# Odd scan: stabilizer rows spread by broadcast loads instead of products, first-seen tiles scaled on ScalarE

**Profiler page.** How to read it: one execution, slowest core, us unless ns; L and a number is a source line. 1 busy time by engine, 2 the same in 40 slices (tenths; PEclk the granted TensorE clock), 3 DMA queues, 4 the chain that set the end, 5 groups by cost and what they waited for, 6 DMA issues and landing times.

```text
span 2332.0 us, 39464 instructions
## 1 busy us (share of the span) xinstructions
PE 2315.6 (99%) x16468; PEld 2236.7 (96%) x16468; DVE 1570.3 (67%) x2385; ACT 949.1 (41%) x1491; POOL 30.6 (1%) x44
## 2 busy tenths in 40 slices
PE   8999999999999999999999999999999999999999
PEld 8999999989789999999999999999999999999999
DVE  6886776658867876776587777676245768467473
ACT  5433423444656523414364243245215355234142
POOL 0000000000001000000010000000000010000000
PEclk9999999999999999999999999999999999999999
DMA  9352544422101344334224344225221012322132
GB/s 301 127 163 96 190 148 145 166 70 64 48 19 55 105 149 140 114 109 156 86 91 157 115 156 152 85 78 173 90 73 46 19 55 73 109 73 91 56 99 73
DMA packets 203194, 251.58 MB, mean 108 GB/s; under 512 B 13106, under 2 KB 180874, under 8 KB 203018
## 3 DMA queue, kind: packets, MB, share of 16 engines
q1 hardware_dynamic: 202594, 248.89, 32.5%
q10 hardware_dynamic: 424, 0.18, 0.0%
HBM read 245.76 MB, written 3.28 MB: 107 GB/s over the span
## 4 chain that ended last, share of the span: by engine, by line
PE 91%; DVE 3%; ACT 2%; DMA 2%; issue 1%; SPq 1%; POOL 0%; DVEq 0%; ACTq 0%
PE banks L1111 80%; PE banks L1264 1%; PE banks L1443 1%; PE banks L1442 1%; PE banks L1441 1%; DMA w_raw<-ffn_w_in 1%; PE banks L1588 1%; PE banks L1600 1%; PE banks L1615 1%; DMA mod_first<-w_mod 1%; SPq L1072 0%; SPq L879 0%; PE banks L1809 0%; DVE w_lo L2658 0%; ACT w_hi L2041 0%
## 5 line engine op out<-in xcount | busy, mean ns | idle before, releaser
L1111 PE MATMUL banks<-b_hi,w_hi 128*128 128x320 f32 x2496 | 775.8, 311 | 2.9 <-DVE b_lo L2833 1.2
L1111 PE MATMUL banks<-b_hi,w_lo 128*128 128x320 f32 x2496 | 771.2, 309 | 0.0
L1111 PE MATMUL banks<-b_lo,w_hi 128*128 128x320 f32 x2496 | 771.2, 309 | 0.0
L1111 PEld LDWEIGHTS banks<-b_hi,w_hi 128*128 128x128 f32 x2496 | 468.5, 188 | 15.8 <-issue 9.6
L2041 ACT ACTIVATE w_hi<-w_raw 128x1024 fp32r<-128x1024 f32 x296 | 310.4, 1056 | 403.2 <-PE banks L1111 228.9
L1111 PEld LDWEIGHTS banks<-b_lo,w_hi 128*128 128x128 f32 x2496 | 468.6, 188 | 0.0
L1111 PEld LDWEIGHTS banks<-b_hi,w_lo 128*128 128x128 f32 x2496 | 468.6, 188 | 0.0
L2658 DVE TENSOR_TENSOR w_lo<-w_raw,w_hi 128x1024 fp32r<-128x1024 f32 x296 | 361.4, 1223 | 152.1 <-ACT w_hi L2041 150.6
L1111 PE MATMUL banks<-hid_hi,w_hi 128*128 128x320 f32 x1664 | 400.1, 311 | 0.5 <-DVE hid_lo L2962 0.5
L1111 PE MATMUL banks<-hid_lo,w_hi 128*128 128x320 f32 x1664 | 396.2, 309 | 0.0
L1111 PE MATMUL banks<-hid_hi,w_lo 128*128 128x320 f32 x1664 | 396.2, 309 | 0.0
(11 more groups left out here) (343 smaller groups left out, 2409.6 us busy)
## 6 DMA issues: line engine op xcount, KB each, us to landing
w_raw<-ffn_w_in SPq DMA_DIRECT2D x176, 512.0 KB, 4.8
mod_grain<-w_mod SPq DMA_DIRECT2D x78, 512.0 KB, 6.0
w_raw<-ffn_w_out SPq DMA_DIRECT2D x64, 512.0 KB, 4.4
last_grain<-w_mod SPq DMA_DIRECT2D x40, 512.0 KB, 5.2
w_raw<-ffn_w_out SPq DMA_DIRECT2D x32, 384.0 KB, 3.6
w_raw<-w_in_odd SPq DMA_DIRECT2D x20, 512.0 KB, 4.7
mod_first<-w_mod SPq DMA_DIRECT2D x6, 1024.0 KB, 11.8
w_raw<-w_in_even SPq DMA_DIRECT2D x12, 512.0 KB, 5.8
```

The lines of the kernel that those rows point to most:

```text
L1111: ins = pe.matmul(o, w3[w], v3[v][cols], start=first and i == 0, stop=last and i == 2, skip_group_check=onto_read)
```

**Old kernel.**

- time, median of 3: 2334.97 us
- span of the profiled execution: 2332.0 us
- PE busy in the span: 2315.6 us (99%)
- DVE / ACT busy in the span: 1570.3 us (67%) / 949.1 us (41%)
- stretch 1778 to 1799 us: PE 20.63, DVE 16.84, ACT 15.36 of 21.00 us
- stretch 1799 to 1837 us: PE 37.50, DVE 34.51, ACT 15.62 of 38.00 us
- granted TensorE clock, both stretches: 1.00

**Task.**

```python
m_t = jnp.maximum(log_inter, jnp.max(log_d, axis=-1))
w_intra = jnp.exp(log_d - m_t[..., None])
w_prev = jnp.exp(log_inter - m_t)
a = w_intra * jnp.einsum('bthd,bshd->bhts', qc, kc)
num = (jnp.einsum('bhts,bshe->bthe', a, vc)
       + w_prev.transpose(0, 2, 1)[..., None] * jnp.einsum('bhed,bthd->bthe', C, qc))
den = a.sum(-1) + w_prev * jnp.einsum('bhd,bthd->bht', n, qc)
denom = jnp.maximum(jnp.abs(den), jnp.exp(-m_t)).transpose(0, 2, 1)[..., None]
hc = num / denom
...
C_new = w_p[..., None, None] * C + jnp.einsum('bhs,bshe,bshd->bhed', w_s, vc, kc)
```

**Patch.** The rows of m (64 rows of 128) are stored once to a tensor in HBM, and each group's four rows (2 KB) are loaded from there onto all 128 partitions, 256 KB, into a buffer of `w_prev`. There are four such buffers in place of three. ScalarE's exponential later overwrites the rows in place. The load of group n from 4 on waits for the scores and the state update of group n - 4. Its place in the queue of transfers is between the weight loads of the output projection, and the state's stores come behind the last of these loads.

Numerators use two bank pairs in turn (a third for the last group). ScalarE scales the tile of a first-seen group; VectorE scales and adds that of a second-seen group. For groups 4 and 9 VectorE adds the mask for all four heads in one operation, and ScalarE's exponential, in four operations, takes the gate as its bias; the other groups keep the old form.

```diff
-        w_prev = place("w_prev", [P, SETS, CH, P], at=a0 + 6144)
+        PREV_SETS = SETS + 1
+        w_prev_most = place("w_prev_most", [P, SETS, CH, P], at=a0 + 6144)
+        w_prev_last = place("w_prev_last", [P, CH, P], at=hl + 2048)
+        w_prev = [w_prev_most[:, c] for c in range(SETS)] + [w_prev_last[:, :, :]]
+        m_all = nc.dram_tensor("m_all", (GR, P), F32, kind="Internal").ap()
...
+        def nd_pair(n):
+
+            return 1 if n == NG - 1 else 2 if n % 2 == 0 else 0
...
+        WHOLE_EXPONENTS = [n >= SETS and SEEN[n - SETS] for n in range(NG)]
+
+        def wait_for_m(eng, n):
+
+            c = n % PREV_SETS
+            eng.wait_ge(block_in[c], BLOCK_LOADS[c] + 16 * (n // PREV_SETS + 1))
...
-                for i in range(4):
+                def load_m(n):
+
+                    t, d = GROUPS[n]
+                    if n >= PREV_SETS:
+                        sp.wait_ge(a_ready, n - PREV_SETS + 1)
+                        sp.wait_ge(st_taken, n - PREV_SETS + 1)
+                    r = row_of(t, d)
+                    sp.dma_start(w_prev[n % PREV_SETS].rearrange("p h t -> p (h t)"),
+                                 m_all[r:r + CH, :].rearrange("h t -> (h t)").partition_broadcast(P))\
+                        .then_inc(block_in[n % PREV_SETS], 16)
+
+                for i in range(2):
                     load_mix(OU + 10 + i, wo, KT, slice(256 * i, 256 * (i + 1)))
+                sp.wait_ge(gate_dve, 6)
+                sp.dma_start(m_all[:, :], m_rows[:, 0, :]).then_inc(rows_out, 16)
+                sp.wait_ge(rows_out, 16)
+                sp.wait_ge(w_used, OU + 9 + 1)
+                for n in range(PREV_SETS):
+                    load_m(n)
+                load_mix(OU + 12, wo, KT, slice(512, 768))
+                load_m(PREV_SETS)
+                load_mix(OU + 13, wo, KT, slice(768, 1024))
+                for n in range(PREV_SETS + 1, NG):
+                    load_m(n)
...
-                def bcast(n):
...
                     if n == 0:
                         pe.wait_ge(four_lo, 3)
+                    elif n == 1:
+                        pe.wait_ge(k_kept_act, 4)
+                        pe.wait_ge(k_kept_dve, 3)
                     elif n < NG - 1:
-                        pe.wait_ge(h_done, n)
+                        pe.wait_ge(h_done, n - 1)
...
-                    if n + SETS < NG:
-                        bcast(n + SETS)
                     states(n)
...
+                pe.wait_ge(h_done, NG - 2)
                 first_out_pair(OU + 10, range(CH, KT), range(CH), last_turns, lambda k: pe.wait_ge(c_lo, k + 1))
...
-                    act.activation(w_intra[:, c, :, :], w_intra[:, c, :, :], ACT.Exp, scale=-1.0).then_inc(intra_done, 1)
+                    if WHOLE_EXPONENTS[n]:
+                        for h in range(CH):
+                            r = row_of(t, d, h)
+                            tile = w_intra[:, n % SETS, h, :]
+                            ins = act.activation(tile, tile, ACT.Exp, scale=-1.0, bias=ab[:, 0, r:r + 1])
+                    else:
+                        tile = w_intra[:, n % SETS, :, :]
+                        ins = act.activation(tile, tile, ACT.Exp, scale=-1.0)
+                    ins.then_inc(intra_done, 1)
                     for h in range(CH):
                         r = row_of(t, d, h)
-                        ins = act.activation(w_prev[:, c, h, :], bank[BCAST_BANK[c]][:, h * P:(h + 1) * P], ACT.Exp, scale=-1.0,
-                                             bias=m_start[:, r:r + 1])
+                        tile = w_prev[n % PREV_SETS][:, h, :]
+                        ins = act.activation(tile, tile, ACT.Exp, scale=-1.0, bias=m_start[:, r:r + 1])
...
+                def finish_first(n):
+
+                    t, _ = GROUPS[n]
+                    act.wait_ge(den_ready, n + 1)
+                    if n > 0:
+                        act.wait_ge(h_done, n)
+                    for h in range(CH):
+                        ins = act.activation(h_tok[:, t, h, :], nd_of(n, h)[:, 0:P], ACT.Copy, scale=den[:, n % 2, h:h + 1])
+                    ins.then_inc(h_done, 1)
...
-                for n in range(SETS, NG):
-                    weights(n)
-                    values(n)
-                act.wait_ge(state_stored, 16 * 4)
+                for n in range(NG):
+                    if not SEEN[n]:
+                        finish_first(n)
+                    if n + SETS < NG:
+                        weights(n + SETS)
+                        values(n + SETS)
+                act.wait_ge(results_stored, 32 + 16 * 4)
...
-                    dve.wait_ge(bcast_ready, n + 1)
+                    wait_for_m(dve, n)
...
+                    tile, m_rows_of = w_intra[:, n % SETS, :, :], w_prev[n % PREV_SETS]
+                    if WHOLE_EXPONENTS[n]:
+                        ins = dve.tensor_tensor(tile, m_rows_of, masks[:, d, :].unsqueeze(1).to_broadcast([P, CH, P]), ALU.add)
+                    else:
+                        for h in range(CH):
+                            r = row_of(t, d, h)
+                            ins = dve.scalar_tensor_tensor(out=tile[:, h, :], in0=m_rows_of[:, h, :], scalar=ab[:, 0, r:r + 1],
+                                                           in1=masks[:, d, :], op0=ALU.subtract, op1=ALU.add)
...
                     invert_den(n)
-                    finish(n)
+                    if SEEN[n]:
+                        finish_second(n)
                     if n + SETS < NG:
                         exponents(n + SETS)
                     update_state(n)
```

More of the change, by code:

```diff
@@ L113, in trunk @@
         table_call = place("table_call", [P, 1])
-        den = place("den", [P, C_HEADS])
+        den = place("den", [P, 2, C_HEADS])
         rms = place("rms", [P, 2, len(SUM_TILES)])
@@ L162, in trunk @@
         x_kept_dve = sem("x_kept_dve")
-        mod_first_in = [sem(f"mod_first_in{r}") for r in range(QUAD)]
+        block_in = [sem(f"block_in{r}") for r in range(QUAD)]
+        BLOCK_LOADS = (32, 32, 32, 64)
         mod_first_sum = sem("mod_first_sum")
@@ L268, in trunk @@
         att_hi = sem("att_hi")
-        cache_stored = sem("cache_stored")
+        rows_out = sem("rows_out")
         early_added = sem("early_added")
@@ L427, in trunk @@
         end_kept = sem("end_kept")
-        bcast_ready = sem("bcast_ready")
+        den_ready = sem("den_ready")
         x_ready = sem("x_ready")
@@ L443, in trunk @@
         c_lo = sem("c_lo")
-        state_stored = sem("state_stored")
+        results_stored = sem("results_stored")
         GROUPS = [(0, 0), (0, 1)]
@@ L453, in trunk @@
         STATE_GROUPS = [n for n in range(NG) if n < NG - 2]
-        BCAST_BANK = (0, 1, 3)
         H_TURNS = [(t, n) for n, (t, _) in enumerate(GROUPS) if SEEN[n]]
@@ L465, in tiles_until @@
             return sum(not same for same in SAME_TILE[:n + 1])
+        def nd_pair(n):
+            return 1 if n == NG - 1 else 2 if n % 2 == 0 else 0
         def nd_view(n):
-            return bank2[1 if n == NG - 1 else 2][:, :, :].rearrange("p b (j c) -> p b j c", j=2)
+            return bank2[nd_pair(n)][:, :, :].rearrange("p b (j c) -> p b j c", j=2)
         def nd_of(n, h):
-            return bank[(2 if n == NG - 1 else 4) + h // 2][:, h % 2 * 2 * P:h % 2 * 2 * P + P + 1]
+            return bank[2 * nd_pair(n) + h // 2][:, h % 2 * 2 * P:h % 2 * 2 * P + P + 1]
+        WHOLE_EXPONENTS = [n >= SETS and SEEN[n - SETS] for n in range(NG)]
+        def wait_for_m(eng, n):
+            c = n % PREV_SETS
+            eng.wait_ge(block_in[c], BLOCK_LOADS[c] + 16 * (n // PREV_SETS + 1))
         def den_pairs(tile):
@@ L1011, in even_sp @@
                 sp.wait_ge(qk_done, 1)
-                sp.dma_start(out["new_cache_k"][0, 0], k_tok[:, 0, :, 0, :]).then_inc(cache_stored, 16)
-                sp.dma_start(out["new_cache_v"][0, 0].rearrange("t h d -> t (h d)"), v_tok[:, 0, :]).then_inc(cache_stored, 16)
-                sp.wait_ge(cache_stored, 32)
+                sp.dma_start(out["new_cache_k"][0, 0], k_tok[:, 0, :, 0, :]).then_inc(results_stored, 16)
+                sp.dma_start(out["new_cache_v"][0, 0].rearrange("t h d -> t (h d)"), v_tok[:, 0, :]).then_inc(results_stored, 16)
+                sp.wait_ge(results_stored, 32)
             def odd_sp():
@@ L1051, in odd_sp @@
                     sp.dma_start(out["new_state_C"][0, 0, d].rearrange("h e k -> e h k"), c_end[d][:, :, :])\
-                        .then_inc(state_stored, 16)
+                        .then_inc(results_stored, 16)
                 with nc.allow_non_contiguous_dma(reason="1024 values of state n, one per partition"):
-                    sp.dma_start(out["new_state_n"][0, 0].rearrange("d h k -> k d h"), n_end[:, :, :]).then_inc(state_stored, 16)
+                    sp.dma_start(out["new_state_n"][0, 0].rearrange("d h k -> k d h"), n_end[:, :, :]).then_inc(results_stored, 16)
```

(50 more changed lines are left out.)

**After the run.** Run time stayed within half a per cent, up by 0.22%.

The changed kernel takes 2339.45 us (median of 14 runs, 2338.15 to 2340.85), the kernel before 2334.64 us on the same occasions: 4.81 us slower, ratio 1.0022, 95% interval 1.0015 to 1.0029.

The account below looks back on a forecast made before the run. The prediction took VectorE to bound the scan at 4.47 us a group, with TensorE nearly as full. Its terms, 2.4 + 1.0 - 1.2 - 0.8 = +1.4 us, gave 2336.4 us, range 2331.0 to 2341.5.

Parts of the forecast that it names:

- The loop: Scan, groups 5 to 8: load waits for update, exponents for load; about 5.1 us against 4.47, 2.4 us lost.
- The way to a larger loss that the prediction named: Scan: 128-fold read lands in about 4.5 us, four groups lose 1.5 us more each, 2342.4 us; slower 0.19.
- The saving of two groups: Groups 4 and 9 use the whole exponent form and hardly wait for loads: perhaps 0.4 us saved each.
- The weights: Scan: the load of group 5 queues behind 1 MB of weights, 1.0 us more.
- the lead-in and the first group together: Before the scan: spreading products removed, 2.92 us of the chain; about 1.2 us counted saved, including the first group's scaling.
- Moving the scaling to ScalarE: Scan: scaling of a first-seen tile, 0.61 us on VectorE, moves to mostly idle ScalarE; no separate term in the sum.

**Why the prediction was right in its mechanism and its range, and its loss too small.**

**The verdict.** The prediction was no change beyond 0.2%, with a slight loss: 2336.4 us, in a range of 2331.0 to 2341.5. The kernel takes 2339.45 us, 4.81 us or 0.22% more than before. The direction and the range held. Whether the loss is above or below 0.2% the runs can't say (interval 0.15 to 0.29%). The predicted loss of 1.4 us was 3.4 us too small.

**The main cause of the loss.** Each load of m rows must wait until a state update has freed its buffer, and the exponents of the next step on VectorE, which stand ahead of the next update, wait for that load. Update, load, exponents and update form a loop of 5.30 to 5.47 us, of which the transfer is 3.03 to 3.17 us, where VectorE's own work, with TensorE nearly full beside it, had set a period of 4.47 us. Four groups lose 0.83 to 0.99 us each, 3.76 us in all. With two more buffers, so that a load waits for the update of six groups earlier in place of four, the waits for loads are gone, the periods are 3.79 us, and the kernel takes 2331.05 us: 3.2 us less than the kernel before in place of 4.8 us more. That shows the main cause. (In that run group 4's load also goes out ahead of the 1 MB of weights that had delayed it. With the weights moved ahead of that load alone, one run took 2339.57 us: no gain by itself.) The Trainium skill, page DMA: Bandwidth & Descriptors, section Rules for kernel authors, advises to issue a transfer early, compute, and wait on its semaphore late, so that its fixed cost overlaps; the run with six buffers agrees, by 8.0 us.

**The loop was seen, but sized too small.** The prediction put it at 3.0 us of load and 2.07 us of exponents and update, 5.1 us, a loss of 0.6 us in each of four groups, 2.4 us together. The load was 3.03 to 3.17 us, and from its landing to the next load's issue 2.27 us passed. The prediction ended the update where VectorE's next operation starts; by that measure it is 2.09 us after the change. But the update is over only 0.10 us behind that start (1813.20 us against 1813.10), and the signals at both ends of the transfer take another 0.08 us. Together about 5.4 us a step in place of 5.1; over four steps that is the 1.4 us between 2.4 and 3.76. The way to a larger loss that the prediction named, loads that land in 4.5 us, did not come about in these four groups.

**The saving of two groups did not come.** Two groups, 4 and 9, form their exponents in one operation for all four heads, and the prediction counted 0.4 us saved in each, with hardly a wait. The operation did shrink, from 1.12 to 0.69 us, but ahead of it stood a load: 0.80 us of waiting in the one case and 0.40 us in the other. Over these two steps the kernel lost 1.73 and 0.17 us. The 1.73 us also hold 0.82 us of waiting for TensorE, which ran at half its clock there.

**The weights did delay a load, but another one.** The prediction had the 1 MB of output weights delay group 5's load by 1.0 us, as the one issued behind it. It was group 4's load, issued 0.39 us ahead of the weights, that took 5.03 us in place of about 3.1. With the weights issued before it, that load's wait was gone and its step took 5.78 us in place of 6.67. Taken together, the prediction's terms for the weights and for groups 4 and 9 came to a loss of 0.2 us, and the steps of these two groups lost 1.90 us: its largest miss, 1.7 us.

**The step left out: TensorE's clock.** The removed products had kept TensorE busy ahead of the scan. Without them it stood idle for 1.75 and 1.60 us, and the granted clock was 0.50 (1.2 GHz) from 1791 to 1797 us, where it had been 1.00. The Trainium skill, page TensorE: Matmul & The Clock Gate, section What's actually happening, says that the throttled state is the default and that activity releases it; the trace agrees, and with filler products in these gaps the clock stayed at 1.00. The prediction had counted 1.2 us saved in the lead-in and the first group together. The lead-in gave 0.98 us, and 0.36 us of it was lost in the first group, where VectorE waited 0.94 us for a product at the lower clock. But the clock does not set the loss: with it kept up, the kernel still took 2339.11 us, 4.86 us more than the kernel before. In that run's trace the scan was 1.0 us ahead at group 3 and lost it again to two loads of 3.3 and 3.9 us. A part of the loss, up to about 2 us by that run's interval, could still hang on the clock.

**Moving the scaling to ScalarE bought nothing in the loop.** The prediction counted no gain for the four looped groups, and that was right: with the scaling back on VectorE the kernel took 2339.73 us, 5.48 us above the kernel before and not to be told apart from the changed kernel, because most of that work then stands in a wait: VectorE's waits for the four loads fell from 6.2 to 3.8 us.

**The sum.** Of the 5.15 us that the scan lost in the trace, the four looped groups hold 3.76 (predicted 2.4), the steps of groups 4 and 9 hold 1.90 (predicted 0.2), the lead-in and the first group give back 0.62 (predicted 1.2), and 0.11 lie in the last step. None of these came out better than forecast, so no miss made up for another: that the time still lies in the range is due to the range's width.

**What the rest of the change is worth.** With six buffers the kernel is faster than before the change by 0.13% (interval 0.04 to 0.23%), 3.2 us. That gain was in the change, and the loop took it and 4.8 us more.

**What to carry to other kernels.**

When a product that feeds a loop is replaced by a transfer, draw the cycle from the event that frees the buffer to the event that frees it next, and add every duration on it: a transfer that fits beside the work in bytes can still set the period by its latency. Four buffers were not enough and six were, because six let the issue run two periods further ahead, at a cost of 4 KB per partition; five were not tried. TensorE, when work is taken off it, can also lose its clock, as it did here from 1.00 to 0.50 behind two gaps of 1.75 and 1.60 us, so look at its gaps as well as at its busy time.

**What the runs showed of the hardware.**

- A transfer of 256 KB from a 2 KB source onto 128 partitions mostly landed in 3.0 to 3.3 us from issue when no bulk load was under way (three times, in the runs' traces, in 3.5 to 4.0 us, for a reason not found). Ordinary 256 KB loads took 2.8 and 3.1 us, so reading one source 128 times cost little or nothing extra.
- Transfers issued later can slow one already under way: 1 MB issued 0.39 us behind a 256 KB load stretched it to 5.03 us (5.01 and 4.54 us in two other runs); with the 1 MB ahead of it the load landed in 3.0 us.
- ScalarE's exponential of 128 by 128 took 386 ns a piece with its source in SBUF, in place, and 363 ns with the source in a bank: four in 1.26 us against 1.13 us. VectorE's exponent step showed no such gain from leaving the bank (1.14 against 1.12 us for four).
